# Casting the weights on another timetable, a shorter route for the head sums, and a penalty product on fewer columns

## The edit

Three things. First, in the first slot the weights of u, uh, mq, dz, mz and pz are no longer direct: they are cast in groups of four blocks to the DRAM copy and loaded from it. The casts stand at 18 listed plan times from 70 to 520 in place of one every 13 from 45 on, with u, dz, mq, mz and pz first in order; the plan allows a cast 24 to land rather than 22, counts a direct load as later ready, and issues one up to 26 ahead. Second, the sums of the two heads go from their rows straight into the two halves of `esc`, without the DRAM table `sumd` and the transfer E1 that read it. Third, the edge penalty product of the first three heads writes the 128 columns of its own diagonal block and not all columns from `t.lo` to `t.hi`.

```diff
-CAST_FROM, CAST_GAP, CAST_LANDS = 45.0, 13.0, 22.0
+CAST_AT = (70.0, 85.0, 100.0, 115.0, 130.0, 160.0, 175.0, 190.0, 300.0, 320.0, 345.0, 370.0, 395.0, 420.0, 445.0, 470.0, 495.0,
+           520.0)
+CAST_LANDS = 24.0
 def direct(key):
-    return key[0] in ("mk", "mv", "uh") or (key[0] in ("k", "v", "q", "mq", "u") and key[1] == 0) \
-        or (key[0] in ("dz", "mz", "pz") and key[1] == 0)
+    return key[0] in ("mk", "mv") or (key[0] in ("k", "v", "q") and key[1] == 0)
 def cast_order():
-    out = [("v",)] + [cast_of((kind, 1, 0)) for kind in ("k", "q", "dz", "mq", "mz", "u", "pz")]
+    out = [cast_of((kind, 1, 0)) for kind in ("u", "dz", "mq", "mz", "pz")] + [("v",)] + [cast_of((kind, 1, 0)) for kind in ("k", "q")]
...
-        for i, c in enumerate(self.casts):
-            self.cast_at[c] = CAST_FROM + CAST_GAP * i
-            self.book("pool", self.cast_at[c], ("cast", c), 0.6)
+        for c, t in zip(self.casts, CAST_AT):
+            self.cast_at[c] = t
+            self.book("pool", t, ("cast", c), 0.6)
...
             at = self.soonest(key[0]) + LANDS[key[0]] + 0.8
-            if not direct(key[1]):
+            if direct(key[1]):
+                at = max(at, self.soonest(key[0]) + 2.0 * LANDS[key[0]] + 2.0)
+            else:
                 at = max(at, self.cast_at[cast_of(key[1])] + CAST_LANDS + LANDS[key[0]])
...
         t = self.issue_dma(t - 0.6, ("sumb", j, hp), 2.3)
-        t = self.issue_dma(t, ("E1", j, hp), 2.3)
         t = self.book("dve", t, ("E2", j, hp))
...
             for key, k, old, t in self.users[ring]:
+                ahead = max(ahead, 26.0) if ring != "row" and direct(key) else ahead
...
-                    ins = e.matmul(ps[:, g * 512 + t.lo:g * 512 + t.hi], lhsT=TK[32 * g:32 * g + 7, k0:k0 + 128],
-                                   rhs=TQ[32 * g:32 * g + 7, t.lo:t.hi], start=False, stop=True, tile_position=(32 * g, 0))
+                    q0 = g * 512 + t.kt * 128
+                    ins = e.matmul(ps[:, q0:q0 + 128], lhsT=TK[32 * g:32 * g + 7, k0:k0 + 128],
+                                   rhs=TQ[32 * g:32 * g + 7, t.kt * 128:t.kt * 128 + 128], start=False, stop=True,
+                                   tile_position=(32 * g, 0))
...
-                e.wait_ge(S["sumc"], N["sumc"][j, hp])
+                e.wait_ge(S["sum"], N["sum"]["b", j, hp])
                 e.reciprocal(out=esc[:, :], in_=esc[:, :]).then_inc(dve, 1)
...
                 if key != (0, 0):
-                    e.wait_ge(S["sumc"], N["sumc"][(key[0], key[1] - 1) if key[1] else (key[0] - 1, 3)])
-                e.dma_start(out=sumd[1:2, :], in_=EA[0:1, :, :].rearrange("p c q -> p (c q)")).then_inc(S["sum"], 16)
+                    e.wait_ge(S["rec"], N["rec"][(key[0], key[1] - 1) if key[1] else (key[0] - 1, 3)])
+                e.dma_start(out=esc[64:128, :], in_=EA[0:1, :, :].rearrange("p c (a b) -> p (c a) b", b=16)).then_inc(S["sum"], 16)
...
-                e.dma_start(out=sumd[0:1, :], in_=er[64:65, :, :].rearrange("p c q -> p (c q)")).then_inc(S["sum"], 16)
+                e.dma_start(out=esc[0:64, :], in_=er[64:65, :, :].rearrange("p c (a b) -> p (c a) b", b=16)).then_inc(S["sum"], 16)
...
-            elif kind == "E1":
-                key = item[1:]
-                e.wait_ge(S["sum"], N["sum"][("b",) + key])
-                if key != (0, 0):
-                    e.wait_ge(S["rec"], N["rec"][(key[0], key[1] - 1) if key[1] else (key[0] - 1, 3)])
-                e.dma_start(out=esc[:, :], in_=sumd.rearrange("g (a b) -> (g a) b", b=16)).then_inc(S["sumc"], 16)
-                N["sumc"].mark(key)
```

More of the change, by code:

```diff
@@ L793, in drain @@
         while which or self.part_way:
+            assert self.t < 5000.0, (which[:3], self.part_way)
             if self.urgent():
@@ L885, in run @@
         while self.rest or self.after or self.part_way:
+            assert self.t < 5000.0, (self.rest[:3], self.after)
             if self.urgent():
@@ L990, in build @@
     hres = nc.dram_tensor("hres", [NSLOT * CH, D], F32).ap()
-    sumd = nc.dram_tensor("sumd", [2, 1024], F32).ap()
     recd = nc.dram_tensor("recd", [2, 1024], F32).ap()
@@ L1114, in build @@
         N["cast", c] = Tally(16)
-    for n in ("gb", "const", "csmall", "csmall2", "mem", "sum", "sumc", "rec", "recb", "uhst0", "uhst1",
+    for n in ("gb", "const", "csmall", "csmall2", "mem", "sum", "rec", "recb", "uhst0", "uhst1",
               "uhst2", "uhst3", "uhs", "xst", "xt", "ot", "qdup0", "qdup1", "qdup2", "qdup3"):
```

## The program it belongs to

```python
h = layer_norm(x, ln_in_g, ln_in_b)
proj = einsum('bsd,de->bse', h, w_in)          # float32, 1024 x 7168
pool_u, pool_z, dq, dk, dv, diff_z, mq, mem_z, gates = split(proj)
# A: causal means over 2/4/8/16 tokens minus the token, 128x128 map, silu(pool_z)
# B: 8 heads, each with two softmax maps of width 32, values of width 64
sc = einsum('bqhcd,bkhcd->bhcqk', q, k) * 32**-0.5 - slope[h] * (q_pos - k_pos)
p = softmax(where(q_pos >= k_pos, sc, -inf))
a = p[:, :, 0] - lam * p[:, :, 1]
att = rms_norm(a @ v) * (1 - lam_init) * silu(diff_z)
# C: 4 heads over 256 memory tokens, softmax, silu(mem_z)
y = einsum('bsnc,ncd->bsnd', stack(A, B, C), w_branch)
out = einsum('bsd,de->bse', sum(sigmoid(gates + b_gate) * y), w_out)
return layer_norm(2**0.25 * h + out, ln_out_g, ln_out_b)
```

## The kernel as it stood

| | |
|---|---|
| time, median of 3 runs | 2986.97 us |
| profiled execution, its own time | 2974.96 us |
| its span on the slowest core | 2973.4 us |
| spans of the 8 cores | 2950.5 to 2973.4 us |
| granted TensorE clock, mean by core | 0.926 to 0.934 |
| TensorE busy | 2472.7 us (83%) |
| ScalarE busy | 1759.9 us (59%) |
| VectorE busy | 1438.8 us (48%) |
| GpSimd busy | 509.0 us (17%) |

### One profiled run, no edit

How to read it: one execution, slowest core, us unless ns; L and a number is a source line. 1 busy time by engine, 2 the same in 40 slices (tenths; PEclk the granted TensorE clock), 3 DMA queues, 4 the chain that set the end, 5 groups by cost and what they waited for, 6 DMA issues and landing times.

```text
span 2973.4 us, 52637 instructions; the slowest of 8 cores (2950.5 to 2973.4 us)
## 1 busy us (share of the span) xinstructions
PE 2472.7 (83%) x14668; PEld 1049.4 (35%) x14668; DVE 1438.8 (48%) x2364; ACT 1759.9 (59%) x2099; POOL 509.0 (17%) x506
## 2 busy tenths in 40 slices
PE   4466668798798988888998888988899989899867
PEld 2122223343343433333333333333333334334323
DVE  5154616745626564555445554355553354443514
ACT  1123226666576766666776766767677757777721
POOL 3021301200201121113101121111121111112202
PEclk9766789999899999999999999999999999999969
DMA  9797984553454456434564346445444643543434
GB/s 201 130 141 130 162 184 132 157 145 92 141 141 118 118 158 172 131 102 139 168 174 118 104 139 188 124 128 144 139 142 126 183 134 99 162 132 100 130 119 140
DMA packets 439821, 415.26 MB, mean 140 GB/s; under 512 B 262368, under 2 KB 344928, under 8 KB 433696
## 3 DMA queue, kind: packets, MB, share of 16 engines
q1 hardware_dynamic: 431424, 379.35, 44.5%
q0 software_dynamic: 8128, 32.54, 8.3%
HBM read 367.26 MB, written 92.80 MB: 155 GB/s over the span
## 4 chain that ended last, share of the span: by engine, by line
PE 57%; DVE 12%; issue 9%; DMA 9%; ACT 6%; POOL 4%; SPq 2%; DVEq 0%; POOLq 0%; ACTq 0%
PE ps L1183 29%; PE ps L1258 17%; PE ps L1217 7%; ACT sb_pt L1448 6%; DMA sb_er<-recd 2%; POOL sb_mvr L1857 2%; DMA ktd<-sb_sto 1%; DMA vd<-sb_sto 1%; POOL sb_mvr L1853 1%; DVE sb_stt L1489 1%; PE ps L1280 1%; DVE sb_row L1640 1%; DVE sb_stt L1491 1%; DMA od<-sb_sto 1%; DMA sb_esc<-sumd 1%
## 5 line engine op out<-in xcount | busy, mean ns | idle before, releaser
L1448 ACT ACTIVATE sb_pt<-ps,sb_small 128x1024 bf16<-128x1024 f32 (+3 forms) x1604 | 1476.3, 971 | 554.9 <-PE ps L1217 417.5
L1258 PE MATMUL ps<-sb_pt,sb_vbuf 128*128 128x512 bf16 (+3 forms) x3208 | 761.4, 360 | 135.6 <-DVE sb_pt L1551 46.9
L1183 PE MATMUL ps<-sb_xT,sb_wr 128*128 128x512 bf16 x1792 | 483.3, 408 | 67.3 <-ACT sb_sto L1400 22.8
L1258 PEld LDWEIGHTS ps<-sb_pt,sb_vbuf 128*128 128x128 bf16 x3208 | 248.8, 99 | 500.0 <-issue 365.7
L1183 PE MATMUL ps<-sb_xTt,sb_wr 128*128 128x512 bf16 x1536 | 391.2, 385 | 13.0 <-DMA sb_wr<-wbf_cb 3.5
L1217 PE MATMUL ps<-sb_QX,sb_kbuf 32*128 32x512 bf16 (+3 forms) x1600 | 290.3, 358 | 66.5 <-ACT sb_pt L1448 56.1
L1217 PE MATMUL ps<-sb_QT,sb_kbuf 32*128 32x512 bf16 (+3 forms) x1608 | 290.5, 356 | 52.2 <-ACT sb_pt L1448 44.9
L1183 PEld LDWEIGHTS ps<-sb_xT,sb_wr 128*128 128x128 bf16 x1792 | 178.4, 103 | 292.9 <-issue 141.9
L1853 POOL TENSOR_SCALAR sb_mvr<-sb_mvr 128x1 f32<-128x1 f32 x100 | 60.8, 608 | 918.4 <-DVE sb_mvr L1494 881.6
L1183 PEld LDWEIGHTS ps<-sb_xTt,sb_wr 128*128 128x128 bf16 x1536 | 147.4, 99 | 188.2 <-issue 32.2
L1183 PE MATMUL ps<-sb_Ot,sb_wbr 128*128 128x512 bf16 x768 | 198.3, 383 | 4.1 <-DVE sb_fb L1691 1.5
(11 more groups left out here) (122 smaller groups left out, 2565.0 us busy)
## 6 DMA issues: line engine op xcount, KB each, us to landing
sb_wr<-wbf_cb SPq DMA_DIRECT2D x388, 256.0 KB, 3.7
sb_kbuf<-ktd SPq DMA_DIRECT2D x218, 128.0 KB, 3.3
sb_vbuf<-vd SPq DMA_DIRECT2D x218, 128.0 KB, 3.5
sb_wbr<-wbf_br SPq DMA_DIRECT2D x64, 384.0 KB, 4.1
sb_row<-x_own SPq DMA_DIRECT2D x32, 512.0 KB, 5.3
sb_row<-x_oth SPq DMA_DIRECT2D x32, 512.0 KB, 5.1
hres<-sb_row SPq DMA_DIRECT2D x32, 512.0 KB, 3.1
sb_er<-recd SPq DMA_DIRECT2D x64, 256.0 KB, 4.7
```

Of the source, the lines that this page charges most:

```text
L1183: ins = e.matmul(bank(k, n), lhsT=pairs[i][0], rhs=pairs[i][1], start=(i == 0), stop=(i == len(pairs) - 1))
L1258: ins = e.matmul(ps[:, (4 + c) * 512 + t.lo:(4 + c) * 512 + t.hi], lhsT=vb[:, kv, :], rhs=pt[:, t.kt % 2, c * 512 + t.lo:c * 512 + t.hi], ...
L1448: e.activation(out=pt[:, par, :].rearrange("p (c q) -> p c q", c=2)[:, :, t.lo:t.hi], in_=ps[:, 2 * par * 512:(2 * par + 2) * 512].rearran ...
```

## Measured

New time over old: 0.9878, so faster.

The time fell from 2986.97 to about 2950 us: two runs each, 2985.37 and 2986.97 us before and 2949.78 and 2952.85 us after. The ratio is 0.9878, 95% interval 0.9850 to 0.9907, so 36 us. The forecast was 2912 us, with a range that ended at 2980: the direction was right, the gain was half of what was forecast.

The account below looks back on a forecast made before the run. The prediction took DMA traffic in the first 430 us to bound the kernel where the change acts. It summed 55 + 12 + 8 = 75 us off 2987, so 2912 us, range 2855 to 2980 us.

Parts of the forecast that it names:

- The first stretch is bound by DMA traffic, and thinning it shortens it: First 430 us: DMA engines 96% then 85% busy; plain loads and moved casts take out 109 of about 378 us busy.
- The 55 us come off the end: Half of the 109 us of DMA time removed from the crowded stretch, 55 us, was estimated to shorten the whole kernel.
- The head sums' shorter route gives 12 us in the crowd and nothing later: Head sums lose a landing that took 17.00 us; six such chains in the crowded stretch give 12 us, later ones hidden.
- The narrow product gives 8 us: Penalty product, median 318 ns, nears 211 ns in 144 of 192 cases: 15 us at most, 8 counted for overlap.
- The rival of the prediction: First slot's weights wait for cast plus second transfer, casts until 520 hit attention traffic: 3010 us; chance of slower 0.05.

## Looking back

### Why the prediction was half right

The kernel went from 2986.97 to about 2950 us where 2912 had been forecast: a gain of 36 us (28 when it was measured again) in place of 75. The times of slots below are means over the eight cores of one trace. A slot ends with the transfer that takes its last pair of head sums out of the tile `er`; by it slot 0 ended at 426.8 us before and at 375.6 after.

**The first stretch is bound by DMA traffic, and thinning it shortens it: right.** The prediction took 109 us of DMA time out and counted half of it, 55 us. On core 1 the DMA engines were busy for 87.5% of slot 0's 435 us before and 68.3% of its 374 us after, that is 380 and 255 us, so 125 us went out. The cast timetable alone, without the other two parts, brought the end of slot 0 from 426.8 to 376.8 us, 50 us. Cutting only ten bulk casts out of the kernel before (those that the timetable moves out of slot 0) brought 37 of them; the rest goes with the rest of the timetable, in which 24 loads went from the casting queue (15 us to landing) to the plain one (4.4 us). That the half came out so well is in part luck: it was a round estimate, and no row gives it.

**The 55 us come off the end: this is the step that failed first.** The ten bulk casts were treated as gone once they had left the crowded stretch; what they would cost in the next slot was priced nowhere in the sum. They cost 27 us there: slot 1 went from 205.7 to 242.6 us, and with those casts cut to almost nothing, at unchanged places, it took 215.1; the timetable alone took 232.2, 26.5 over the kernel before. Before the change this slot had half of its DMA time free (share 0.53) and was run by matrix products. With the casts the share was 0.73, still short of full, but the median store of 128 KB landed in 3.7 us instead of 1.7, the chain of waits passed over to landings of up to 10.9 us, and TensorE's granted clock fell from 0.93 to 0.87. With the casts cut the store landed in 2.2 us and the clock was 0.90. The other 10 us of slot 1's growth come with the direct sums and the narrow product: beside the old timetable the two made it 8 us longer, too (213.9 us). Why they do is open.

**The head sums' shorter route gives 12 us in the crowd and nothing later: wrong in both halves.** Under the new timetable slot 0 ended at the same time with the route and without it (375.6 against 376.3 us, both with the narrow product). Under the old one, with the crowd still there, the route and the narrow product together ended slot 0 at 434.4 us, 8 us later than before. The 2 us for each of six chains are near the median landing of 2.6 us from the table in the first 560 us, of which 17.00 us was the longest; only four of the six chains lie in slot 0. And the long landing did not belong to the table: without it, on core 1, the one transfer left at this place took 14.50 us, where the two had taken 22.2; at the end of slot 0 the mean over the cores shows no gain from it. Later, where the prediction called the chains hidden, the route with the plan that goes with it decides: with the timetable and the narrow product but the table kept, slots 2 to 7 take 2225.1 us, and 2197.6 us with the direct route. That is 28 us, and without them the change is worth nothing that can be measured (0.9978).

**The narrow product gives 8 us: not seen.** Its median fell from 318 to 212 ns, as forecast. The timetable with the direct sums alone had the ratio 0.9899, and 0.9878 with the narrow product, within each other's intervals.

**The rival of the prediction** named the right mechanism, casts until 520 that collide with attention's traffic, but not its size: it would have had to eat all of the gain.

**The main cause of the outcome**, then: the timetable wins 50 us in slot 0 and loses 27 of them to the same casts in slot 1, the other two parts lose 10 more there, and the rest is kept only because, with the direct sums and their plan, slots 2 to 7 stand at 2198 us where the timetable alone needs 2226. That the forecast came as near as half of its gain is owed in part to those 28 us, which it did not foresee.

What stays open is why slots 2 to 7 need the direct sums. The kernel before takes 2202 us there with the table, too, so it is the new timetable with the table that is slow. The direct route also changes the order of work that the planner makes, in some fifth of SyncE's transfers, and the two were never fully apart: one run kept the new order under the old route, stood 75 us longer before the reciprocal, and took 2230.2 us there. A kernel with the new route in the old order was not tried. Open, too, is why the direct route with the narrow product makes the kernel 14 us slower under the old timetable, 8 in slot 0 and 8 in slot 1; its plan also has another order of work.

### What to carry to other kernels

Work that is moved out of a crowded stretch has to be priced where it lands, and the price there is set by what that stretch waits for: one at half of its DMA share still lost 27 us to 9.4 MB of casts, as its chain of waits passed from matrix products to single landings. Follow a landmark that both programs have through the whole run before a difference of totals is explained; here a gain of 18 us at the last landmark was made of minus 51, plus 37 and minus 4. A long landing in a crowd need not go away with its transfer: when the one of 17.00 us was taken out, the transfer before it landed in 14.50 us instead of 5.18. And where a planner stands between cause and time, try the parts in pairs as well as singly: two parts at 0.9994 and 1.0048 made 0.9878.

### What the runs showed of the hardware that was not expected

- Transfers of the hardware queue slow down beside bulk casts before the DMA share is full: at a share of 0.73 against 0.53, a 1024 KB store landed in 13.3 us instead of 4.6 and 128 KB stores in 5.7 instead of 2.2. With the casts cut to 32 KB they landed in 4.9 and 3.0 us. The Trainium skill's page "DMA: Bandwidth & Descriptors", section "Latency and other measured facts", puts the access latency of the device memory at 0.2 us on average and 2 us at high load; the growth seen here goes the same way, and no run separates memory latency from queueing in the engines.
- A penalty product on 128 columns took 212 ns in place of 318 (medians; before, most were on 256 to 512) and moved no total that could be measured. The 144 recorded from 640 to 2830 us in the kernel before would be 46 us end to end at that median, and filled 14.17 us of TensorE's time, so they overlap; after, 128 recorded in the same window filled 9.78 us.
